# The last two outputs of the state-space stage, placed behind 13 of 16 tiles of the gate's first two blocks

**Profiler page.** The page is one execution under the profiler, slowest core; times in us unless marked ns, Lnnn a source line. Parts: engine busy times, 40 slices in busy tenths (PEclk is TensorE's granted clock), DMA queues, the critical chain, the costliest instruction groups (busy, mean ns, idle before and its releaser), DMA issues.

```text
span 2854.5 us, 52641 instructions
## 1 busy us (share of the span) xinstructions
PE 2761.2 (97%) x19980; PEld 2521.2 (88%) x19980; DVE 2249.6 (79%) x3003; ACT 1267.3 (44%) x1775; POOL 466.5 (16%) x461
## 2 busy tenths in 40 slices
PE   8799999999989999999999999989999999999998
PEld 3788888888889999999999998989878888888887
DVE  7887877777869988889888778987888875666655
ACT  1334444444434544434444334444355553455542
POOL 4061111011023111000111111234401110000121
PEclk9899999999999999999999999999999999999999
DMA  9989887787756888878888876768867766655563
GB/s 361 352 275 371 294 277 267 261 267 259 263 178 232 295 296 287 281 234 302 300 295 304 270 245 215 241 205 281 310 218 242 265 183 187 194 185 186 183 183 111
DMA packets 241693, 724.50 MB, mean 254 GB/s; under 512 B 50912, under 2 KB 59872, under 8 KB 240736
## 3 DMA queue, kind: packets, MB, share of 16 engines
q1 hardware_dynamic: 185184, 666.98, 68.9%
q10 hardware_dynamic: 56320, 54.93, 6.2%
HBM read 700.58 MB, written 25.43 MB: 254 GB/s over the span
## 4 chain that ended last, share of the span: by engine, by line
PE 87%; DVE 6%; issue 3%; DMA 2%; ACT 1%; POOL 1%; ACTq 0%; SPq 0%; DVEq 0%; POOLq 0%
PE proj L1827 31%; PE proj L1830 15%; PE proj L1832 11%; PE proj L1834 11%; PE proj L1833 11%; DVE acc L1025 2%; PE pmisc L1856 1%; PE proj L1826 1%; DMA raw<-in_w_in 1%; DMA ada<-in_ada_w 1%; DVE w_lo L1116 1%; PE ps L1915 1%; PE ps L1942 1%; PE proj L1915 1%; PE ps L2026 1%
## 5 line engine op out<-in xcount | busy, mean ns | idle before, releaser
L566 ACT ACTIVATE w_hi<-raw 128x1024 fp32r<-128x1024 f32 (+1 forms) x896 | 935.6, 1045 | 1411.3 <-PE proj L1834 580.0
L1116 DVE TENSOR_TENSOR w_lo<-raw,w_hi 128x1024 fp32r<-128x1024 f32 (+1 forms) x896 | 1107.1, 1236 | 467.1 <-ACT w_hi L566 462.3
L1827 PE MATMUL proj<-h_hl,w_hi 128*128 128x512 f32 x3232 | 1139.5, 400 | 6.5 <-DVE work L1294 3.9
L1830 PE MATMUL proj<-h_hl,w_lo 128*128 128x256 f32 x3030 | 851.5, 281 | 0.0
L1827 PEld LDWEIGHTS proj<-h_hl,w_hi 128*128 128x128 f32 x3232 | 599.0, 189 | 138.0 <-DVE work L1294 4.2
L1830 PEld LDWEIGHTS proj<-h_hl,w_lo 128*128 128x128 f32 x3030 | 574.6, 190 | 7.3
L1832 PE MATMUL proj<-h_hl,w_hi 128*128 128x256 f32 x1888 | 548.6, 291 | 30.0 <-DVE h_hl L1071 11.0
L1833 PE MATMUL proj<-h_hl,w_hi 128*128 128x256 f32 x1888 | 538.8, 285 | 0.0
L1834 PE MATMUL proj<-h_hl,w_lo 128*128 128x256 f32 x1888 | 538.6, 285 | 0.0
L1832 PEld LDWEIGHTS proj<-h_hl,w_hi 128*128 128x128 f32 x1888 | 366.1, 194 | 38.7 <-issue 12.7
L1025 DVE SCALAR_TENSOR_TENSOR acc<-ada,cs,acc 128x1024 f32<-128x1024 f32 x285 | 392.0, 1375 | 0.6 <-DMA ada<-in_ada_w 0.3
(11 more groups left out here) (259 smaller groups left out, 2441.9 us busy)
## 6 DMA issues: line engine op xcount, KB each, us to landing
raw<-in_w_up SPq DMA_DIRECT2D x352, 512.0 KB, 5.5
ada<-in_ada_w SPq DMA_DIRECT2D x348, 512.0 KB, 5.9
raw<-in_w_in SPq DMA_DIRECT2D x224, 512.0 KB, 5.8
raw<-in_w_down SPq DMA_DIRECT2D x128, 448.0 KB, 3.8
raw<-in_w_down SPq DMA_DIRECT2D x64, 512.0 KB, 3.8
raw<-in_w_out SPq DMA_DIRECT2D x32, 512.0 KB, 5.1
raw<-in_ssm_w_in SPq DMA_DIRECT2D x32, 512.0 KB, 4.9
raw<-in_ssm_w_gate SPq DMA_DIRECT2D x32, 512.0 KB, 5.7
```

The source lines that it names most:

```text
L566: nc.scalar.activation(w_hi[:, j % LAG, 0:nk * P], raw[:, j % s.ring, 0:nk * P], ACT.Copy).then_inc(hi_ready, 1)
L1116: V.tensor_tensor(w_lo[:, j % LAG, 0:nk * P], raw[:, j % s.ring, 0:nk * P], w_hi[:, j % LAG, 0:nk * P].bitcast(F32), ALU.subtract).then_in ...
L1827: ins = mm(both, w_hi[:, j % LAG, w], hl[:, k].rearrange("p c t -> p (c t)"), start=(k == 0), stop=end)
L1830: ins = mm(o, w_lo[:, j % LAG, w], hi[:, k, :], start=False, stop=False)
```

**Starting point.**

| | before |
|---|---|
| profiled execution | 2856.33 us, span 2854.5 us |
| TensorE matmul busy | 2761.2 us, 97% |
| VectorE busy | 2249.6 us, 79% |
| ScalarE busy | 1267.3 us, 44% |
| chain that ended last | PE 87%, DVE 6%, issue 3%, DMA 2% |
| TensorE busy, 1880 to 1885, 1885 to 1890, 1895 to 1900 us | 4.22, 2.66, 3.14 of 5 us |
| granted clock in these three | 0.66, 0.74, 1.00 |

**Task.**

```python
def s5_mixer(h, w_in, log_step, a_re, a_im, b_re, b_im, c_re, c_im, d_skip, w_gate, w_out):
    u = h @ w_in
    ...
    y = lax.map(lambda us: _s5_core(us, lb_re, lb_im, bb_re, bb_im, cr, ci), ug)   # the scan over time
    y = y.reshape(B, T, D_MODEL) + d_skip * u
    g = jax.nn.gelu(y)
    g = g * jax.nn.sigmoid(g @ w_gate)
    return g @ w_out
```

**Patch.** The first two steps of the gate stay as they are. `outputs(14)` and `outputs(15)` move behind step 2 of TensorE, and steps 2 and 3 there are cut at tile 13 in place of the cut by pieces: step 2 holds tiles 8 to 12 of block 0 and then of block 1, step 3 the last three of each. `skip` of blocks 13 to 15 moves behind VectorE's part of piece 3. What ScalarE held behind step 2 with a due of 3 or more comes behind step 3, so behind its part of piece 3.

```diff
+LAST_TILES = {"heads": 2, "outputs": 3}
@@ ScalarE, stage gate
-            carry = run_steps(act, s.count, s.length, high(s), late, carry=sooner(carry, 2), keep=True)
+            carry = run_steps(act, s.count, s.length, high(s), late, carry=sooner(carry, 3), keep=True)
@@ VectorE, stages ssm_in and gate
-                late.setdefault(2 * n + 12, []).append(skip(n))
-            carry = run_steps(dve, s.count, s.length, low(s), late, done=LO_FIRST, keep=True)
+                late.setdefault(2 * n + 12 if n < KT - 3 else 3 * KT + n, []).append(skip(n))
+            over = run_steps(dve, s.count, s.length, low(s), late, done=LO_FIRST, keep=True)
+            carry = sooner({due: over[due] for due in over if due < KT}, 2)
+            carry[3] = [f for due in sorted(over) if due >= KT for f in over[due]]
...
-            carry = run_steps(dve, s.count, s.length, low(s), late, carry=sooner(carry, 2), keep=True)
+            carry = run_steps(dve, s.count, s.length, low(s), late, carry=carry, keep=True)
@@ TensorE, products
-                    if cross == "heads" and isinstance(i, int) and i == 0 and j in (1, 2, 3):
+                    if cross in LAST_TILES and isinstance(i, int) and i == 0 and j in (1, 2, 3):
                         if j == 1:
                             piece(i, 2, 0)
                         for n in (1, 3) if j > 1 else ():
-                            piece(i, n, 0 if j == 2 else 2 if n == 1 else 1, HEADS - 2, j == 3)
+                            piece(i, n, 0 if j == 2 else 2 if n == 1 else 1, KT - LAST_TILES[cross], j == 3)
@@ TensorE, stages ssm_in and gate
-                late.setdefault(2 * n + 7, []).append(outputs(n))
-            carry = run_steps(pe, s.count, s.length, products(s, h_hi, h_lo, h_ready(2), True), late, keep=True)
-            stream("gate", a_hi, a_lo, lambda k: pe.wait_ge(g_lo, k), True, sooner(carry, 1))
+                late.setdefault(2 * n + 7 if n < KT - 2 else 3 * KT + n, []).append(outputs(n))
+            over = run_steps(pe, s.count, s.length, products(s, h_hi, h_lo, h_ready(2), True), late, keep=True)
+            carry = sooner({due: over[due] for due in over if due < KT}, 1)
+            carry[2] = [f for due in sorted(over) if due >= KT for f in over[due]]
+            stream("gate", a_hi, a_lo, lambda k: pe.wait_ge(g_lo, k), "outputs", carry)
```

**Effect.** Run time stayed within half a per cent, up by 0.15%.

| | before | changed |
|---|---|---|
| median of 20 runs | 2858.89 us | 2861.92 us |
| lowest, highest | 2854.91, 2861.15 | 2859.70, 2867.12 |
| ratio, 95% interval | | 1.0015, 1.0009 to 1.0022 |
| profiled execution, span | 2856.33, 2854.5 | 2865.18, 2863.4 |

The changed kernel is slower by 0.15%, 4.3 us (0.0015 x 2859), between 2.6 and 6.3 us by the interval; the two medians lie 3.0 us apart. The profiled execution is one of the slower ones of its kernel: its span is 8.9 us above the one of before, and 4.1 us of that have already passed where the change begins (`outputs(13)` starts at 1878.80 us, and at 1874.69 before), in code that both kernels share. All times of the stage are therefore compared from the start of `outputs(13)`.

A forecast was written before the change was run, and what follows sets the result against it. It took VectorE's turns and scans of blocks 14 and 15 to bound the kernel near 1880 us. 1887.6 + 3.2 + 2.2 + 2.2 = 1895.2 against 1891.4, with 0.3 for ScalarE, moved the end about 4 us: 2864.5 us, range 2859 to 2870.

The forecast's parts named there:

- the end follow the last skip: After outputs(15), skip(15) releases SyncE's gate weight loads, so TensorE's restart and the end move by about 4 us.
- That tiles 8 to 12 of block 1 would wait for `w_lo`: TensorE's tiles need piece 3's w_lo, made behind both VectorE turns, done at 1887.6; TensorE idles some 7 us ahead.
- The sum that places the end of `outputs(15)`: w_lo done 1887.6, 15 slow matmuls 3.2 us, two fast outputs 2.2 each: 1895.2, against 1891.4 before.
- The 0.3 us more for ScalarE's later carried work: ScalarE's carried work holds a bank of block 1 a little longer, adding 0.3 us.
- That nothing else held the outputs: Ahead of the outputs it counted only turns, w_lo and 15 matmuls; moving skip(13) ends VectorE's turns about 0.6 us sooner.
- That nothing is given back behind the restart: Behind the restart at the gate TensorE is full, so the delay of about 4 us stays.
- The strongest way to the other side: If late loads don't govern the restart, 30 matmuls leaving the tail behind outputs(15) save 3.6 us: about 2857 us.
- The time of 2864.5 us: Whole kernel: predicted 2864.5 us, range 2859 to 2870; within 0.2% 0.63, slower by over 0.2% 0.32.

**Why the prediction came out right, and what it had not seen.**

The measured outcome, 0.15% slower, has one main cause with two arms: the change put two operations of VectorE behind both of its turns of blocks 14 and 15 (`turn_in`, scan and `turn_out`, on which the two outputs depend), and each of them holds `outputs(15)` in its own way. The first is `w_lo` of the gate's piece 3, the low part of the weights for the second half of block 1: TensorE's tiles 8 to 12 of block 1 need it, and both outputs stand behind these tiles in TensorE's order. The second is `skip(13)`: gelu(13) on ScalarE needs it, and behind gelu(13) in ScalarE's order stands the widened C that `outputs(15)` needs.

Put ahead of the last turn together, they bring the time back to 1.0005 of before, an interval that holds 1. `w_lo` alone leaves 1.0015, `skip(13)` alone 1.0017. Of these three only the first and the last ran in one set, with medians of 2858.81 and 2864.31 us. The intervals of 1.0005 (0.9996 to 1.0014) and 1.0015 (1.0006 to 1.0024) overlap, so for `skip(13)` the evidence is in the traces: in them `outputs(15)` starts 15.0 us behind `outputs(13)`, on the widened C, with `w_lo` alone early, and 13.4 us behind it, on the turns, with both. All that stayed changed in the kernel with both early (ScalarE's later carried work, the later skips of blocks 14 and 15, TensorE's order) shows no cost in it.

In what follows the restart is the first matmul of the gate's block 2, behind the last idle time of TensorE there; places are given in us from the start of `outputs(13)`.

- **The prediction let the end follow the last skip, not TensorE's own matmuls.** That was right. The last skip ended 4.0 us later and TensorE restarted 4.2 us later. The prediction named the way, by SyncE, which starts the gate's weight loads only behind that skip. With the gate's `ada` loads (from `in_ada_w`, in SyncE's list between the weight loads) put three steps later, which frees the weight loads from it, the changed kernel took 2857.21 us and the old one 2854.47, against 2858.42 for the unchanged old one beside them.
- **That tiles 8 to 12 of block 1 would wait for `w_lo`** was right and is in the trace: 6.7 us on that wait, forecast "some 7".
- **The sum that places the end of `outputs(15)`** held nearly term by term. In the times of the kernel before (4.11 us taken off) it is: `w_lo` done 1887.2, forecast 1887.6 (its own terms, 1886.3 and 1.23, give 1887.5); 15 matmuls 3.6 us, forecast 3.2; `outputs(14)` 2.2, as forecast; `outputs(15)` 2.4, forecast 2.2; so 1895.5 against 1895.2. That the 15 matmuls would be slow and the outputs fast was a guess, without which the sum ran from 2.4 to 7 us, and the clock happened to do it: 0.51 granted while the 15 ran, 1.00 behind them.
- **The 0.3 us more for ScalarE's later carried work** did not come: from the kernel product of block 13 to `outputs(13)` both kernels take 7.46 us.
- **That nothing else held the outputs** was wrong. The prediction counted the late `skip(13)` only as 0.6 us saved for VectorE, and not as the start of the second arm. With TensorE's order put back alone the kernel still took 2862.92 us, ratio 1.0015, and the chain went exactly there. The number was right by luck in this: in the changed kernel the second arm was ready sooner than the first (C widened at 1893.95, `outputs(15)` at 1897.14) and hid behind it.
- **That nothing is given back behind the restart** was right, and a little more is lost. TensorE had been idle 5.5 us ahead of the restart, against 2.1 before, and 26 matmuls followed at 0.21 us where 14 had; at about 0.09 us each this is some 1.1 us, the step from +4.2 at the restart to +5.2 at the last norm, nearly the end of the kernel. The timed +4.3 us (2.6 to 6.3) holds both.
- **The strongest way to the other side**, that the 30 matmuls leaving the tail are worth 3.6 us once the loads don't govern, is not borne out: with the loads freed in both kernels, the changed one still ran on about 2.9 us later. The loads had hidden only some 1.3 us of what the moved matmuls save (4.2 - 2.9). Behind the last skip TensorE had less left to do, but it idled more: 1.6 us for the last tile of the gate's right-hand side, from GpSimd, and 1.8 us for the drained bank, against 1.2 us for `w_lo` in the old kernel with its loads freed. The 2857 us that the prediction gave for this way also left out that `outputs(15)` comes 4 us later; with that it would be about 2861.
- **The time of 2864.5 us** is 2.6 us above the measured 2861.92. Of that, 1.4 us come from its base, the median of three runs (2860.27, where 20 runs gave 2858.89), and 1.2 us from the step, 4.2 us where the medians lie 3.0 apart and the ratio says 4.3.

Of the clock: the matmuls of 256 columns started every 0.21 us while the granted clock was at its lower level and every 0.12 us at the upper one. The Trainium skill, "TensorE: Matmul & The Clock Gate", section "Wait — 56ns, not 53.3ns?", gives N / 1.2 GHz for the start-to-start time of matmuls at the lower level; an estimate from that for 256 columns is 0.213 us, and the trace agrees.

Why none of the orders tried gained: in the old kernel TensorE idled while VectorE turned blocks 14 and 15, but the end depended on the end of the turns, not on how much of TensorE's work was left. Filling that idle time with 30 matmuls (3.6 us) could help only what stands behind `outputs(15)`, where the weight loads hid them; with the loads freed they were worth some 1.3 us, less than the delay of `outputs(15)`.

Open: whether the kernel with `w_lo` and `skip(13)` early is a little faster or slower than before. Its trace says 0.5 us faster, with `outputs(15)` at full clock in that execution, its timed runs 1.0005 with an interval of 0.0009 to each side. The traced execution took 2857.74 us, while five of its eleven runs took 2861.9 to 2862.7 us; what `outputs(15)` took in those is not known. A kernel with both early and the `ada` loads later was not tried.

**What to carry to other kernels.**

When work is moved to a later step on one engine, list everything that stands behind it in every in-order engine that it feeds, not only its direct consumer: here a 0.66 us skip held an unrelated copy on ScalarE, and through it the critical matmuls. Filling an idle engine helps only if what is put in needs nothing from the engine it was waiting for; the tiles moved here needed 1.2 us of VectorE's work that was queued behind the very turns TensorE waited on. And a wait in SyncE's list of loads holds all that stand behind it: in the old kernel one `ada` load sat 38 us on the last skip, and moving that class of loads three steps later took 0.13% off (ratio 0.9987, 0.9978 to 0.9996), in part because fewer matmuls ran at the lower clock behind the idle time.

**What the runs showed of the hardware.**

The granted clock did not follow the length of the idle time ahead alone. Behind an idle time of 3.0 us, with matmuls already slow ahead of it, the matmuls of `outputs(15)` took 4.06 us; behind one of 2.8 us, with TensorE at full clock ahead of it, the same instructions took 2.45; behind 4.4 us they took 4.46. Matmuls of the gate ran at the lower clock behind 2.1 us of idle time in the old kernel, and at the upper one behind 1.8 us in the changed kernel with its `ada` loads later. ScalarE's table load for the sigmoid took 1.28 us in all eight kernels, directly ahead of the sigmoid that drains the bank; in seven of them TensorE waited for that.

The Trainium skill, "ScalarE: Activation LUTs", section "What ACT_TABLE_LOAD costs", has about 1283 ns for the load and 1380 ns for a drain with it. The trace agrees with the first figure and not with the second: in the changed kernel the operation ahead of the load ended at 1907.47 us, the load ran from 1907.48 for 1.28 us, and the sigmoid began at 1908.77. The measurement decides: 1.3 us in all.
